# A two-layer convolution and attention backbone: block 0's q behind the next block's k and v, norms scaled before they are lowered, and modulation rows one place later

### Which function is being tuned?

```python
for l in range(DEPTH):                       # DEPTH = 2, D_MODEL = 1024, float32
    mod_x = einsum(silu(c), w_mod[l]) + b_mod[l]          # 3 * 1024 columns
    shift_x, scale_x, gate_x = split(mod_x, 3)            # the same for the context, with c_ctx
    hx = rms_norm(x, norm_w[l]) * (1.0 + scale_x) + shift_x
    hc = rms_norm(ctx, norm_w[l]) * (1.0 + scale_c) + shift_c
    px, pc = project(hx, w_in[l]), project(hc, w_in[l])   # conv inputs, q, k, v, gates
    # windowed attention of 128-token blocks with rotary q and k and a sink; the context's own attention
    y_a = (b_g * short_conv(c_g * u, conv_w)) * silu(z_a) @ w_a_out
    y_b = (attn * silu(z_b)) @ w_b_out
    x = x + gate_x * ((sigmoid(g_a) * y_a + sigmoid(g_b) * y_b) @ w_o[l])
    # layer 0 does the same for ctx
return rms_norm(x, final_norm_w)
```

### What was edited?

In the opening, the sum, shift and scale and norm of block 1 come behind block 0's k, ahead of its v. From block 1 on, q of the block before is multiplied behind k and v of this one, and the last q by itself at the end. Within a block's norm VectorE scales all three parts and then lowers all three. When the sum of layer 0's gates and what VectorE makes of it have been placed, the rows due there are owed to the next place. The slots ahead of the first scores go from five to four.

```diff
@@ modulate
                             it.append(("modsum", due.pop(0)))
                             if it[-1][1].n == KT:
                                 it.append(("modv", 0, 2 * KT, 3 * KT))
+                                owed.append(n)
+                                return
                         it.append(rows.pop(0))
@@ build, layer 0
                 it += [("square", j) for j in range(KT)]
                 it += [("stat", 0, 0), ("rstd", 0, 0)] + rows_at(0) + [("spread",)]
-                it += summed(0) + rows_at(1)
-                for j in range(KT):
-                    it += summed(j + 1) + first("k", j) + rows_at(j + 2) + first("v", j) + first("q", j)
+                it += summed(0) + rows_at(1) + first("k", 0) + summed(1) + rows_at(2) + first("v", 0)
+                for j in range(1, KT):
+                    it += summed(j + 1) + first("k", j) + rows_at(j + 2) + first("v", j) + first("q", j - 1)
+                it += first("q", KT - 1)
                 it += [("table",)] + k + v + slots
                 fill(1)
                 modulate()
                 it.append(("vturn", 0))
                 fill(1)
                 it += [("stack", keys, n) for n in range(3)] + stacks
-                fill(5)
+                fill(4)
@@ VectorE, norm0
                     k = item[1]
                     dve.wait_ge(moda_ready, moda_count(0, k))
-                    for part in range(2):
-                        dve.wait_ge(acc_ready, part + 1)
+                    for part in range(3):
+                        dve.wait_ge(acc_ready, min(part, 1) + 1)
                         if k:
                             dve.wait_ge(hl_ready, norm_before(0, part, k - 1) + 1)
                         scaled(0, part, k, hf[:, part])
-                    lowered(0, 0, k, hf[:, 0])
-                    if k:
-                        dve.wait_ge(hl_ready, norm_before(0, 2, k - 1) + 1)
-                    scaled(0, 2, k, hf[:, 2])
-                    for part in (1, 2):
+                    for part in range(3):
                         lowered(0, part, k, hf[:, part])
```

### What did one profiled run look like?

How to read it: one execution, slowest core, us unless ns; L and a number is a source line. 1 busy time by engine, 2 the same in 40 slices (tenths; PEclk the granted TensorE clock), 3 DMA queues, 4 the chain that set the end, 5 groups by cost and what they waited for, 6 DMA issues and landing times.

```text
span 720.9 us, 15291 instructions; the slowest of 8 cores (715.0 to 720.9 us)
## 1 busy us (share of the span) xinstructions
PE 665.6 (92%) x5336; PEld 641.6 (89%) x5336; DVE 391.1 (54%) x879; ACT 264.5 (37%) x565; POOL 26.3 (4%) x21
## 2 busy tenths in 40 slices
PE   2689998999999998999999899999999698999995
PEld 1579898999998998899999899999899598999995
DVE  1556766556666477356655531435446794564423
ACT  3433743433433344234343422115334453233212
POOL 0000000000000000000000000000026400000000
PEclk9989999999999999999999999999999999999998
DMA  8992313121231311232122395452374336567571
GB/s 214 329 320 79 115 31 118 60 96 60 81 117 32 116 60 59 90 120 83 62 89 85 125 311 212 134 183 85 103 255 151 116 118 209 191 219 218 191 232 30
DMA packets 27770, 99.12 MB, mean 137 GB/s; under 512 B 2992, under 2 KB 4656, under 8 KB 27568
## 3 DMA queue, kind: packets, MB, share of 16 engines
q1 hardware_dynamic: 27552, 95.51, 40.5%
q10 hardware_dynamic: 144, 2.63, 1.1%
HBM read 97.61 MB, written 0.52 MB: 136 GB/s over the span
## 4 chain that ended last, share of the span: by engine, by line
PE 71%; DVE 12%; issue 8%; ACT 5%; DMA 2%; DVEq 1%; SPq 1%; POOL 0%; ACTq 0%; POOLq 0%
PE pp L1530 15%; PE pp L1532 15%; PE pp L1531 15%; PE pp L1540 10%; PE pS L1667 2%; DMA xo<-xo_in 2%; PE pM L1568 2%; PE pS L1653 2%; PE pp L1678 2%; PE pS L1654 2%; PE pp L1679 1%; DVE mx L1421 1%; DVE hf L1158 1%; DVE cv L1203 1%; DVE ws L1146 1%
## 5 line engine op out<-in xcount | busy, mean ns | idle before, releaser
L1530 PE MATMUL pp<-hS,ws 128*128 128x256 f32 (+2 forms) x768 | 241.4, 314 | 4.0 <-POOL ws L836 2.5
L1532 PE MATMUL pp<-hS,ws 128*128 128x256 f32 (+2 forms) x768 | 238.3, 310 | 0.0
L1531 PE MATMUL pp<-hS,ws 128*128 128x256 f32 (+2 forms) x768 | 237.9, 310 | 0.0
L1530 PEld LDWEIGHTS pp<-hS,ws 128*128 128x128 f32 x768 | 145.3, 189 | 7.7 <-issue 7.6
L1531 PEld LDWEIGHTS pp<-hS,ws 128*128 128x128 f32 x768 | 145.7, 190 | 0.1
L1532 PEld LDWEIGHTS pp<-hS,ws 128*128 128x128 f32 x768 | 145.6, 190 | 0.0
L1146 DVE TENSOR_TENSOR ws<-raw,ws 128x1024 fp32r<-128x1024 f32 x46 | 56.0, 1220 | 18.0 <-ACT ws L851 17.9
L851 ACT ACTIVATE ws<-raw 128x1024 fp32r<-128x1024 f32 x50 | 52.8, 1056 | 22.7 <-PE pp L1532 22.7
L1007 ACT ACTIVATE tg<-pp 128x384 f32<-128x384 f32 (+2 forms) x48 | 18.4, 384 | 102.4 <-PE pp L1532 79.8
L1447 DVE TENSOR_TENSOR pt<-pS,pt 128x512 fp32r<-128x512 f32 (+1 forms) x56 | 31.4, 609 | 17.1 <-ACT pt L1064 17.1
L1530 PE MATMUL pp<-yS,ws 128*128 128x384 f32 (+1 forms) x128 | 39.9, 311 | 0.0
(11 more groups left out here) (202 smaller groups left out, 1084.5 us busy)
## 6 DMA issues: line engine op xcount, KB each, us to landing
raw<-wt SPq DMA_DIRECT2D x104, 512.0 KB, 4.5
mid<-wt SPq DMA_DIRECT2D x31, 512.0 KB, 5.6
more<-wt SPq DMA_DIRECT2D x29, 512.0 KB, 4.9
early<-wt SPq DMA_DIRECT2D x8, 512.0 KB, 20.5
xs<-xs_in SPq DMA_DIRECT2D x4, 642.0 KB, 9.8
x<-xs_in ACTq DMA_DIRECT2D x1, 2568.0 KB, 13.1
xo<-xo_in SPq DMA_DIRECT2D x4, 254.0 KB, 12.3
out<-h_own SPq DMA_DIRECT2D x2, 256.0 KB, 2.5
```

The lines of the kernel that those rows point to most:

```text
L1530: pe.matmul(o, hi, a[:, 0, k, c], start=first, stop=False)
L1531: pe.matmul(o, hi, a[:, 1, k, c], start=False, stop=False)
L1532: last = pe.matmul(o, lo, a[:, 0, k, c], start=False, stop=end)
```

### How fast was the old version?

| | before |
|---|---|
| median of 3 runs | 721.9 us |
| the profiled execution, its own time | 722.48 us |
| its span | 720.9 us |
| spans of the 8 cores | 715.0 to 720.9 us |
| mean granted clock of the cores | 0.975 to 0.984 |
| PE busy, weight loads busy | 665.6 us (92%), 641.6 us (89%) |
| DVE busy | 391.1 us (54%) |
| ACT busy | 264.5 us (37%) |

### What happened to the run time?

Run time went down by 1.5%.

The changed kernel takes 710.9 us beside 721.3 us, each the median of four runs. One of the four after (709.1, 709.9, 711.8 and 740.0) had a lower clock on one die, and the comparison leaves it out. Ratio 0.9850, 95% interval 0.9834 to 0.9866, so 10.8 us or 1.5% faster. The profiled execution took 709.05 us.

The account below looks back on a forecast made before the run. TensorE, 92% busy, was taken to set the end. From 721.9 us, 4.7 us for the opening and 3.1 us for the rows behind the gates' sum came off, giving 714.1; the forecast was 714.4 us, range 711.0 to 718.8.

Parts of the forecast that it names:

- The side: Whole kernel: faster, chance 0.85, against 0.09 for the same and 0.06 for slower.
- a term for the opening: Opening: 2.3 us of pause plus 3.4 us of lost clock speed, less about 1 us of remaining cold work: 4.7 us less.
- one for the rows behind the gates' sum: Behind the gates' sum at 286.29 us: a slot of projections covers the 3.29 us wait for VectorE, 3.1 us less.
- nothing for the slot: Ahead of the first scores: the filler loses one slot, whose work comes later, not away; no gain counted.
- The step on q: Opening, before block 0's q: other work fills TensorE's 2.29 us idle wait and removes most of 3.4 us lost at low clock.
- scaling all three parts first: Norm in the opening: it fills the 0.4 us in which VectorE waits for ScalarE.
- strongest way to lose: Opening and scores: full weight stream delays earlier rows, clock falls again, TensorE lacks filler: 724.5 us; chance of slower 0.06.
- The half on the filler slot: Before the scores: with one filler slot fewer TensorE stalls there too, part of the losing case at 724.5 us.

### Why was the prediction wrong?

The kernel became 10.8 us faster (ratio 0.9850, 0.9834 to 0.9866), 710.9 us, where 714.4 us and at least 711.0 us had been forecast. The side was right. The forecast had a term for the opening, one for the rows behind the gates' sum and nothing for the slot, and all three were mis-sized.

**The main cause is the opening, and it was worth 7.9 us where 4.7 us were forecast.** With only the opening changed the kernel took 713.8 us beside 722.0 (ratio 0.9891). The step on q held as a mechanism: before, TensorE waited 2.29 us for the low half of q's weights and then ran at a granted clock of 0.50; after, q stands a block later, waits for nothing, and the clock is 1.00 from 38 us on. What failed is the rest of the sum, which took 2.3 us of pause and 2.4 us of clock (3.4 us of lost speed less 1 us that remains) from that one place.

The idle time was put too small. TensorE's idle time in the opening fell by 4.7 us (8.5 to 3.8, medians of the cores), and not by 2.3. The norm had no term at all: scaling all three parts first was said to fill only 0.4 us of VectorE, and the last block's product to be led still by a wait of 1.3 us. With the whole change but the norm's old order the kernel took 714.5 us (0.9908), 4.2 us more than the whole change. VectorE makes a block's norm in 2.85 us and not 3.64, which shortens the opening by 1.8 us in the first blocks and 1.7 us in the last ones, where VectorE leads TensorE; the wait before the last block's product fell from 1.34 to 0.41 us. The filled time recurs in every block, and counts in each block in which VectorE leads.

The new order of k, v and q shortened the opening by 3.3 us (49.8 to 46.5), less than the 4.7 us that had been put on it. About 2.3 us of that is idle time. It comes from two places, and only one was named: besides q's wait, block 1's sum had waited 1.6 to 3.0 us for ScalarE's copy of its rows, and block 0's k now stands ahead of it. The clock gave less than the forecast: by the distances between matmuls, an estimate, the half clock of the opening cost 3.6 us before, 2.8 us with the new order and 1.9 us with the whole change. The stretch at half clock behind q's wait went, but the one ahead of it, around 30 to 36 us, is there before and after.

**The second largest part had been put at nothing: the slot less ahead of the first scores.** The forecast said of it that its work comes later, not away, and gave it no gain. Alone it made the kernel 6.4 us faster (715.2 us beside 722.0, ratio 0.9912). The work does only come later; but all slots thereby move by one against the steps of attention, and the waits of TensorE for pt (the transposed probabilities that the attention product reads) fell from 5.9 us in five waits to 1.2 us in two. Before, the last attention step had no slot left between its transposes and its product, and TensorE paused 2.3 us; now two slots stand there. The first product's pause of 2.2 us went too. Behind these pauses six and three of eight cores had run a stretch at half clock, and none does now. The change was priced only at the place where the diff acts, and not at all the places that it shifts.

**The rows one place later were to bring 3.1 us, and bring nothing.** The pause of 3.29 us behind the gates' sum did go. Alone, however, this part made the kernel 9.3 us slower (730.8 us beside 722.0, ratio 1.0129), since every later row moved as well and two came to stand where their weights had not landed: they were issued while the 2.5 MB load of x was under way, and TensorE waited 5.8 us for them, of 8.2 us for weights in all. With the whole change but five slots again, the kernel took 723.4 us beside 722.0 (1.0023), and the waits for weights were there again, 6.6 us. In the whole change the slot less undoes this: two slots and two rows stand behind the last product of attention, its buffers come free sooner, and the same two weights are issued at 387 us, ahead of the load of x at 390 us, and land at 395 and 406 us. What is left is an exchange. Without this part the whole change took 709.2 us (0.9836, 0.9822 to 0.9851), the same as with it within the intervals: the pause and its half clock against a wait of 1.4 us for a copy at 422 us, 0.5 us more before layer 0's output product and a half clock behind that on six of eight cores.

**The sum.** The two gains alone add up to 14.3 us. Together, with the rows left where they were, they gave 11.8 us, so some 2.5 us are lost in the combination. The slot less shortened the stretch from the opening to layer 0's output by 6.0 us alone and by 5.2 us on top of the new opening (medians of the cores); where the rest goes is not shown. That the total lay as near to the forecast as 3.5 us is luck: one term was too large and two were too small.

**The rival.** The forecast's strongest way to lose had two halves. That the earlier rows of the opening would wait for weights, since the weight stream is full, did not happen there: the waits for weights, at most 1.3 us each, end by 30.2 us before and by 28.2 us after, and none stands behind. That rows wait for weights did happen, 370 us later, when the rows were moved alone. The half on the filler slot, that TensorE would stall for want of it, was wrong in its sign.

### What carries over to other kernels?

When items of one list are shared out among engines, a change of one place moves everything behind it against the fixed steps: price the whole list, step by step, and above all ask which pause gets or loses its filler and which load now comes behind a large transfer. Change parts of such a reordering one at a time: here two of three parts were worth 7.9 and 6.4 us, and the third, harmless in its company, cost 9.3 us alone. Where two engines take turns in leading, a small saving per step on the one that mostly follows still counts in every stretch in which it leads.

### What did the runs show of the hardware?

A short pause of TensorE can be followed by a stretch at half clock, and not on every core. Before, on seven of eight cores the granted clock fell to half (1.2 instead of 2.4 GHz) for 3.4 us behind the pause of 3.3 us at 286 us; with that pause filled by matmuls that nobody reads, it stayed at full clock on all eight. Pauses of 2.2 and 2.3 us were followed by it on six and on three of eight cores, and one of 2.7 us, at the same place as that of 3.3 us, on five of eight with the slot less alone and on all eight with the opening and the slot less. Filling one pause raised the count at the next from three to six, so the loss of a single pause can't be read from one core. The Trainium skill, page TensorE: Matmul & The Clock Gate, Part 1, has an idle state at 1.2 GHz and a busy one at 2.4. The traces agree on the two levels: no record of them has a share other than 0.50 and 1.00.

The recorded clock can miss such a stretch. On the slowest core before it reads 1.00 from 30 to 38 us, while matmuls of 386 columns start 0.32 us apart at 34 us and 0.18 us apart at 50 us. The distance between starts is the check.

Loads from two queues slow each other: with x's 2.5 MB under way from ScalarE's queue and a run of weights behind each other, two weights of 512 KB from SyncE's queue took 9.5 and 12.0 us from issue to landing, where the median of such loads in the same run is 4.7. The busy share of the DMA engines was 0.94 and 0.99 meanwhile, and once x had landed, at 419.8 us, the weights landed mostly 1.2 to 1.8 us apart. The Trainium skill, Trainium Kernel Development and Optimization, Key Constraints, says that transfers of all queues run on the same 16 engines and interleave; the trace agrees.
